# Sending the within-chunk kernel K in two halves, and moving one head's router queries from the start to the second half of slot 1

### What does this kernel compute?

```python
def _s5_mixer(u, h0_re, h0_im, ...):
    bu_re = jnp.einsum('nlgj,gpj->nlgp', uf, bb_re)
    bu_im = jnp.einsum('nlgj,gpj->nlgp', uf, bb_im)
    ...
    _, _, hr, hi = lax.associative_scan(combine, (a_re, a_im, bu_re, bu_im), axis=1)
    y = (jnp.einsum('nlgp,gjp->nlgj', hr, c_re.astype(f32))
         - jnp.einsum('nlgp,gjp->nlgj', hi, c_im.astype(f32))
         + d_skip.astype(f32).reshape(N_GROUPS, GROUP_SIZE) * uf)
    z = jax.nn.gelu(y.reshape(N, L, Dm), approximate=False)
    zz = z @ w_glu.astype(f32)
    out = zz[..., :Dm] * jax.nn.sigmoid(zz[..., Dm:])
    ...

    def one(xb):   # PEER, one block of 128 tokens
        q = (xb @ w_q).astype(jnp.float32).reshape(PEER_BLOCK, PEER_HEADS, 2, PEER_DHALF)
        s = jnp.einsum('bhcd,hcnd->bhcn', q, sk)
        sv, si = lax.top_k(s, PEER_TOPK)
        cand = (sv[:, :, 0, :, None] + sv[:, :, 1, None, :]).reshape(PEER_BLOCK, PEER_HEADS, PEER_TOPK * PEER_TOPK)
        cid = (si[:, :, 0, :, None] * N_KEYS + si[:, :, 1, None, :]).reshape(PEER_BLOCK, PEER_HEADS, PEER_TOPK * PEER_TOPK)
        fv, fi = lax.top_k(cand, PEER_TOPK)
        eid = jnp.take_along_axis(cid, fi, axis=-1)
        g = jax.nn.softmax(fv, axis=-1)
        hpre = jnp.einsum('bd,bhkd->bhk', xb, u_tab[eid])
        a = (jax.nn.gelu(hpre.astype(jnp.float32), approximate=False) * g).astype(xb.dtype)
        return jnp.einsum('bhk,bhkd->bd', a, v_tab[eid])
```

### What does the change do?

In the S5 mixer each half of K is cleared, and its seven shifted copies are sent, as soon as that half is made; the within-chunk rounds run in order 0 to 7 on two semaphores, and all eight are copied out by ScalarE and added by VectorE (before, rounds 0 to 2 stayed in PSUM and the states' part was accumulated onto them).
In the router, the queries of head 1 for tile 1 are both made in row 0 of slot 1 (before, one half was made ahead of the slots), the scores of slot 2 follow at once, and the queries of head 2 lie at rows 8 to 15 of slot 1 instead of rows 0 to 15 in QUERY_AT. The search for slot 2 is at rows 4 to 15 of slot 1, so that its indices are named at row 15 instead of row 13.

```diff
@@ -120,6 +120,7 @@
 QUERY_AT = (0, 2, 4, 6, 10, 12, 14, 15)
+FIRST_QUERY_AT = tuple(range(8, 16))
 GLU_AT = [(j, k) for j in range(2, 10) for k in range(TOPK) if j not in TURNED_IN or k not in QUERY_AT]
@@ -464,7 +465,7 @@
         turned, turned_out = sem("turned"), sem("turned_out")
-        skip_made, k_in, k_ready = sem("skip_made"), sem("k_in"), sem("k_ready")
+        skip_made, k_in, k_ready = sem("skip_made"), [sem(f"k_in{half}") for half in range(2)], sem("k_ready")
         v_ready, v_act = sem("v_ready"), sem("v_act")
@@ -608,10 +609,12 @@
             sp.dma_start(CRAW, io["s5c"]).then_inc(c_in, 16)
-            sp.wait_ge(k_copied, 2)
-            for t in range(Q - 1):
-                sp.wait_ge(zeroed, max(t - 2, 1))
-                sp.dma_start(K[GS * (Q - 1 - t):P, t], K[0:GS * (t + 1), Q - 1]).then_inc(k_in, 16)
+            for half in range(2):
+                sp.wait_ge(k_copied, half + 1)
+                groups = slice(half * PAIRS, (half + 1) * PAIRS)
+                for t in range(Q - 1):
+                    sp.wait_ge(zeroed, max(3 * half + t - 2, 1))
+                    sp.dma_start(K[GS * (Q - 1 - t):P, t, groups], K[0:GS * (t + 1), Q - 1, groups]).then_inc(k_in[half], 16)
             glu = io["w_glu"].rearrange("(k p) n -> p k n", p=P)
@@ -881,13 +884,12 @@
 
-            dve.wait_ge(within_copied, 2 * (PR - 3))
+            dve.wait_ge(within_copied, 2 * PR)
             for r in range(PR):
-                if r >= 3:
-                    dve.wait_ge(y_ready, r + 1)
-                    for g2 in range(2):
-                        kept = within(r)[:, g2]
-                        dve.tensor_tensor(kept, y_bank(r, g2), kept, ALU.add).then_inc(y_added, 1)
+                dve.wait_ge(y_ready, r + 1)
+                for g2 in range(2):
+                    kept = within(r)[:, g2]
+                    dve.tensor_tensor(kept, y_bank(r, g2), kept, ALU.add).then_inc(y_added, 1)
                 if r:
@@ -1156,7 +1158,7 @@
                         halves(j + 2, k - 10)
-                if j < SLOTS - 1 and k == 12:
+                if j < SLOTS - 1 and k == (15 if j == 1 else 12):
                     invert(j + 1)
@@ -1201,22 +1203,18 @@
 
-                if k < 5:
-                    halves(2, k)
-                elif k < 10:
-                    merge(2, k - 5)
-                elif k < 13:
-                    name_experts(2, k - 10)
-                elif k == 13:
+                if 4 <= k < 9:
+                    halves(2, k - 4)
+                elif 9 <= k < 14:
+                    merge(2, k - 9)
+                elif k == 14:
+                    for step in range(3):
+                        name_experts(2, step)
+                elif k == 15:
                     name_experts(2, 3)
                     name_experts(2, 4)
-                elif k == 14:
-                    halves(3, 0)
-                    halves(3, 1)
-                    halves(3, 2)
-                else:
-                    halves(3, 3)
-                    halves(3, 4)
+                    for step in range(5):
+                        halves(3, step)
@@ -1303,8 +1301,8 @@
 
-            for i, r in enumerate(range(3, PR)):
-                act.wait_ge(within_ready, i + 1)
+            for r in range(PR):
+                act.wait_ge(within_ready, r + 1)
                 for g2 in range(2):
@@ -1313,12 +1311,10 @@
             for r in range(PR):
-                act.wait_ge(y_ready, r + 1)
                 for g2 in range(2):
-                    if r >= 3:
-                        act.wait_ge(y_added, 2 * (r - 3) + g2 + 1)
+                    act.wait_ge(y_added, 2 * r + g2 + 1)
                     z = Z[0:NC, :, 8 * GS * r:8 * GS * (r + 1)].rearrange("p t (q g j) -> p g q t j", g=2, j=GS)
-                    act.activation(z[:, g2], within(r)[:, g2] if r >= 3 else y_bank(r, g2), ACT.Gelu).then_inc(y_out, 1)
+                    act.activation(z[:, g2], within(r)[:, g2], ACT.Gelu).then_inc(y_out, 1)
                 if r:
@@ -1597,7 +1593,7 @@
 
-                if k == 9 and j in TURNED_IN:
+                if k == (11 if j == 1 else 9) and j in TURNED_IN:
                     q = TURNED_IN[j]
@@ -1605,11 +1601,11 @@
                     late_copies(LATE_IN[j - 1])
-                if k == 3 and j == 1:
+                if k == 1 and j == 1:
                     sc_copy(2)
-                if k == 6 and 0 < j < SLOTS - 2:
+                if k == (11 if j == 1 else 6) and 0 < j < SLOTS - 2:
                     sc_copy(j + 2)
-                if k == 8 and j < SLOTS - 1:
+                if k == (14 if j == 1 else 8) and j < SLOTS - 1:
                     softmax(j + 1)
@@ -1620,10 +1616,11 @@
                     xt_copy(1)
-                    for q, half in ((0, 0), (0, 1), (1, 0)):
-                        turned_copy_of(q, half, columns(1), 2 * q + half + 5)
+                    for half in range(2):
+                        turned_copy_of(0, half, columns(1), half + 5)
                 if k == 0 and j == 1:
-                    turned_copy_of(1, 1, columns(1), 8)
+                    for half in range(2):
+                        turned_copy_of(1, half, columns(1), half + 7)
                 for step in PLAN.scalar.get((j, k), ()):
@@ -1702,15 +1699,12 @@
                           start=False, stop=True, skip_group_check=True).then_inc(k_ready, 1)
-            pe.wait_ge(k_in, 16 * (Q - 1))
-            pe.wait_ge(k_copied, 2)
-
             def within_chunks(r):
 
-                    mm = pe.matmul(out, U[:, 8 * r + i, :], K[:, :, 8 * r + i, :], start=(i < 2), stop=(r >= 3 and i > 5),
+                    mm = pe.matmul(out, U[:, 8 * r + i, :], K[:, :, 8 * r + i, :], start=(i < 2), stop=(i > 5),
                                    skip_group_check=True)
@@ -1724,21 +1718,24 @@
 
-            for i, r in enumerate(range(3, PR)):
-                if i >= 3:
-                    pe.wait_ge(within_copied, 2 * (i - 2))
+            for r in range(PR):
+                if r == 0:
+                    pe.wait_ge(k_copied, 1)
+                if r % 4 == 0:
+                    pe.wait_ge(k_in[r // 4], 16 * (Q - 1))
+                if r == 1:
+                    pe.wait_ge(k_copied, 2)
+                if r >= 3:
+                    pe.wait_ge(within_copied, 2 * (r - 2))
                 within_chunks(r).then_inc(within_ready, 1)
-            for r in range(3):
-                pe.wait_ge(within_copied, 2 * ((3, 4, 2)[r] + 1))
-                within_chunks(r)
             pe.wait_ge(scanned, 1)
             for r in range(PR):
-                if 3 <= r < 6:
-                    pe.wait_ge(y_out, 2 * (r - 2))
-                if r >= 6:
-                    pe.wait_ge(y_added, 2 * (r - 5))
+                if r >= 3:
+                    pe.wait_ge(y_added, 2 * (r - 2))
+                else:
+                    pe.wait_ge(within_copied, 2 * (7, 8, 6)[r])
                 for i in range(8):
@@ -1746,7 +1743,7 @@
                                        CA[rows, ri, q, 1:Q + 1, :].rearrange("p s j -> p (s j)"),
-                                       start=(r >= 3 and i < 2 and ri == 0), stop=(ri == 1), skip_group_check=True)
+                                       start=(i < 2 and ri == 0), stop=(ri == 1), skip_group_check=True)
                 mm.then_inc(y_ready, 1)
@@ -2009,20 +2006,21 @@
                 if k == 0 and j == 1:
-                    queries(1, 1, columns(1), 7, range(KT))
-                if j in TURNED_IN and k in QUERY_AT:
+                    for half in range(2):
+                        queries(1, half, columns(1), 6 + half, range(KT))
+                    scores(2)
+                places = FIRST_QUERY_AT if j == 1 else QUERY_AT
+                if j in TURNED_IN and k in places:
                     q = TURNED_IN[j]
-                    if k == 0:
+                    if k == places[0]:
                         if q < 8:
                             await_both(pe, "xt", {1: FULL, 2: TILES + 1, 3: TILES + (2 if q < 26 else FULL)}[q // 8])
-                    half, first = divmod(2 * QUERY_AT.index(k), KT)
+                    half, first = divmod(2 * places.index(k), KT)
                     queries(q, half, query_columns(q), turned_before(q, half), range(first, first + 2))
                     late_queries(LATE_IN[j], k)
-                if k == 0 and j == 1:
-                    scores(2)
                 if k == 4 and 0 < j < SLOTS - 2:
@@ -2071,8 +2069,8 @@
             pe.wait_ge(xt_copied, 2)
-            for q, half in ((0, 0), (0, 1), (1, 0)):
-                queries(q, half, columns(1), 2 * q + half + 4, range(KT))
+            for half in range(2):
+                queries(0, half, columns(1), half + 4, range(KT))
             slots()
@@ -2095,11 +2093,13 @@
             pool.memset(K[:, 0:4], 0.0).then_inc(zeroed, 1)
-            pool.wait_ge(k_ready, 2)
-            pool.memset(K[0:SD, 4], 0.0).then_inc(zeroed, 1)
             pool.wait_ge(ca_ready, 2)
```

(8 more changed lines are left out.)

### What does the profiler show before the change?

How to read it: one execution, slowest core, us unless ns; L and a number is a source line. 1 busy time by engine, 2 the same in 40 slices (tenths; PEclk the granted TensorE clock), 3 DMA queues, 4 the chain that set the end, 5 groups by cost and what they waited for, 6 DMA issues and landing times.

```text
span 3401.0 us, 28901 instructions
## 1 busy us (share of the span) xinstructions
PE 2764.3 (81%) x7673; PEld 1318.4 (39%) x7673; DVE 2385.6 (70%) x5418; ACT 942.9 (28%) x2216; POOL 2290.5 (67%) x2319
## 2 busy tenths in 40 slices
PE   4888998967779887886787889888987878788776
PEld 4744443333335443332333445443443323333222
DVE  9755677767677776767777778767776666666664
ACT  5212222222232342212233225322222222222221
POOL 1025777767777677767777777677777677677775
PEclk9798999978889999999989999898999999999999
DMA  2258999999999999999999999999999999999998
GB/s 52 94 206 345 408 409 407 399 401 388 398 409 409 401 380 403 409 409 407 408 394 409 405 403 392 387 409 407 389 402 408 408 410 409 405 410 409 401 408 318
DMA packets 365488, 1286.22 MB, mean 378 GB/s; under 512 B 41784, under 2 KB 45496, under 8 KB 364280
## 3 DMA queue, kind: packets, MB, share of 16 engines
q0 software_dynamic: 331776, 1208.11, 90.1%
q1 hardware_dynamic: 33552, 76.27, 6.2%
HBM read 1279.02 MB, written 3.83 MB: 377 GB/s over the span
## 4 chain that ended last, share of the span: by engine, by line
DMA 32%; POOL 28%; PE 20%; issue 14%; DVE 4%; ACT 2%; SPq 0%; DVEq 0%; ACTq 0%; POOLq 0%
DMA arena<-in_peer_u,eid 18%; POOL arena L2123 14%; DMA arena<-in_peer_v,eid 14%; POOL arena L2110 13%; PE ps L1831 11%; PE ps L1760 2%; PE ps L1788 2%; PE ps L1936 1%; DVE arena L1037 1%; PE ps L1699 1%; DVE arena L1007 1%; DVE arena L712 1%; ACT L1388 1%; PE ps L1713 0%; PE ps L1747 0%
## 5 line engine op out<-in xcount | busy, mean ns | idle before, releaser
L1831 PE MATMUL ps<-arena 128*128 128x512 f32 x4040 | 2038.4, 634 | 509.6 <-DMA arena<-in_peer_v,eid 369.4
L1007 DVE CUSTOM_DVE_ANT_0 arena<-arena,ps 128x1024 f32<-128x1024 f32 x1058 | 1290.2, 1219 | 826.4 <-DMA arena<-in_peer_u,eid 823.8
L2123 POOL DMA_INDIRECT arena<-in_peer_v,eid x1152 | 1131.4, 982 | 513.2 <-issue 272.0
L2110 POOL DMA_INDIRECT arena<-in_peer_u,eid x1152 | 1139.5, 989 | 485.9 <-issue 310.4
L1831 PEld LDWEIGHTS ps<-arena 128*128 128x128 f32 x4040 | 749.7, 199 | 1536.3 <-issue 1095.1
L1401 ACT ACTIVATE arena<-ident,av 128x128 f32<-128x128 f32 x882 | 330.2, 397 | 842.2 <-PE ps L1831 750.9
L1788 PE MATMUL ps<-arena 128*128 128x256 f32 (+2 forms) x1088 | 286.1, 394 | 16.7 <-DMA arena<-in_keys 12.6
L1788 PEld LDWEIGHTS ps<-arena 128*128 128x128 f32 x1088 | 203.8, 200 | 158.5 <-issue 130.1
L1029 DVE SCALAR_TENSOR_TENSOR arena<-arena,av 128x1024 f32<-128x1024 f32 x142 | 182.4, 1285 | 34.6 <-DMA arena<-in_peer_v,eid 28.8
L1372 ACT COPY arena<-ps 128x256 f32<-128x256 f32 x72 | 26.8, 372 | 500.3 <-PE ps L1816 500.3
L1760 PE MATMUL ps<-arena 128*128 128x512 f32 (+1 forms) x320 | 156.5, 611 | 0.8 <-ACT arena L575 0.8
(11 more groups left out here) (221 smaller groups left out, 1903.5 us busy)
## 6 DMA issues: line engine op xcount, KB each, us to landing
arena<-in_peer_wq SPq DMA_DIRECT2D x14, 2048.0 KB, 18.7
arena<-in_peer_u,eid POOLq DMA_INDIRECT x1152, 11.2
arena<-in_peer_v,eid POOLq DMA_INDIRECT x1152, 11.1
arena<-in_w_glu SPq DMA_DIRECT2D x2, 4096.0 KB, 14.5
arena<-in_w_q SPq DMA_DIRECT2D x2, 4096.0 KB, 24.8
arena<-in_w_o SPq DMA_DIRECT2D x2, 4096.0 KB, 24.2
arena<-in_keys SPq DMA_DIRECT2D x16, 256.0 KB, 20.5
arena<-in_x SPq DMA_DIRECT2D x10, 256.0 KB, 20.4
```

The costliest lines, as they stand in the source:

```text
L1007: dve.tensor_tensor_reduce(UROWS[:, g % RING, :], UROWS[:, g % RING, :], x, 1.0, 0.0, ALU.mult, ALU.add, hp[:, j % 2, k:k + 1]).then_inc(d ...
L1831: mm = pe.matmul(ps[:, half, :], DIAG[:, (PE_DONE[j] + i) % 4, :], VROWS[:, g % RING, half * 512:(half + 1) * 512], start=(s.first and i = ...
L2110: pool.indirect_dma_start(UROWS[:, g % RING, :], None, io[f"peer_u{SLOT[j].layer}"], bass.IndirectOffsetOnAxis(ap=eid[:, j % 4, k:k + 1], ...
L2123: pool.indirect_dma_start(VROWS[:, g % RING, :], None, io[f"peer_v{SLOT[j].layer}"], bass.IndirectOffsetOnAxis(ap=eid[:, j % 4, k:k + 1], ...
```

### What were the times without the change?

| what | value |
|---|---|
| time, median of 3 runs (lowest to highest) | 3400.89 us (3393.39 to 3409.49) |
| profiled execution: own time / span | 3402.79 us / 3401.0 us |
| busy share of the span: TensorE / VectorE / ScalarE / GpSimd | 81% / 70% / 28% / 67% |
| gathers (software DMA queue) | 1208.11 MB, 90.1% of the 16 DMA engines |
| DMA rate from 300 to 500 us, in stretches of 20 to 50 us | 406 to 409 GB/s |
| one dot product with U rows on VectorE (page, line 1007) | 1.219 us |
| one gather, issue to landing (page, median, U rows) | 11.2 us |
| one load of WQ, issue to landing (page, median) | 18.7 us |

### What did the forecast say?

Behind the start, gathers filling the DMA engines (about 409 GB/s) were taken as the bound, so gains at the start move everything. Router net 6 to 7 us plus mixer about 0.5 us: 7 us faster, 3394 us, range 3383 to 3404 us.

### Faster or slower?

The kernel needs nearly the same time, 0.19% less.

The kernel takes 3395.58 us (median of 20 runs, 3393.14 to 3400.39) against 3401.06 us (median of 20) for the kernel before: ratio 0.9981, 95% interval 0.9973 to 0.9989. That is 5.5 us, 0.19% faster. The profiled execution has a span of 3394.3 us (before: 3401.0).

The account below looks back on a forecast made before the run.

Parts of the forecast that it names:

- The sum: Whole kernel: 7 us faster, 3394 us, below half a per cent, range 3383 to 3404 us; chance 0.88 within 0.5%.
- The router: Router, slots 1 and 2: transfers won by overlapping gathers and weight load, less the late-index gap, net about 6 to 7 us.
- The mixer: Mixer: within-chunk rounds start 12.27 us earlier, at most 3.7 us are free, about 0.5 us is left after the additions.
- Router, what is won: Router, slot 1: the 18.20 us without gathers goes; two windows lack 2.6 and 8.9 us of transfer, 11.5 in all.
- Router, what is given back: Router, slot 2's start: indices come only behind slot 1's last dot product, leaving some 4 to 5 us without transfers.
- The way to the other side: Router, slot 1: weights land well after row 8, TensorE stalls, late indices add their gap; near 3405 us, no separate chance.

### Why was the prediction right?

**The main cause.** The kernel is 5.5 us faster (3395.58 against 3401.06 us, ratio 0.9981, interval 0.9973 to 0.9989), and the larger part comes from the router: with its part alone the kernel took 3397.61 against 3401.18 us (ratio 0.9989, interval 0.9980 to 0.9998). Before, in slot 1, the scores of slot 2 stood behind TensorE's wait for the load of head 2's weights; VectorE's search for slot 2 needs the scores, and its dot products, which free the buffers for U rows, came behind the search, so that GpSimd issued no gather for 18.20 us, until a dot product released it. With the scores first that wait goes. The rest comes from the mixer, 3399.21 against 3401.18 us with its part alone, and there the interval (0.9984 to 1.0004) holds no difference too. The two differences, 3.6 and 2.0 us, add up to the whole, 5.5 us, but each is known to some 3 us only.

**The sum.** It was 3394 us, between 3383 and 3404, and the measured 3395.58 lies within, 1.6 us off. That it is so close is in part luck, since two terms were off in opposite directions. The router was put at 6 to 7 us, and it gave 3.6 (in the trace of the whole change too, where the last gather, counted from the first, gather 0, is 3.6 us earlier). The mixer was put at 0.5 us, and in that trace gather 0 came 2.1 us earlier, more than half of it by the clock and not by the mixer's own path.

**Router, what is won.** The prediction read it from the transfers and not from the wait of 18 us: 11.5 us lacked between 260 and 300 us against a rate of 409 GB/s. The next empty stretch of the DMA engines begins after the change at 298.35 us, so what was won is read up to there. Windows (length, busy time by engine, granted clock, DMA share, GB/s) before, then after:

```profile
280.00:298.35 18.35, 18.35 (x54) 10.63 (x54) 14.96 (x43) 4.31 (x12) 10.35 (x11) 0.92 0.60 209
...
280.00:298.35 18.35, 12.60 (x32) 6.78 (x31) 10.29 (x24) 0.46 (x2) 6.56 (x8) 0.81 1.03 406
298.35:320.00 21.65, 20.28 (x59) 11.21 (x60) 12.75 (x40) 8.40 (x20) 14.58 (x14) 1.00 0.74 254
```

From 260 to 280 us it is 405 instead of 356 GB/s, from 280 to 298.35 us 406 instead of 209. That is 49 GB/s x 20 us + 197 GB/s x 18.35 us = 4.6 MB, or 11.2 us at 409 GB/s. This step held; the issue times alone (16.4 us won by the gather that before came at 302.57 us) would have promised too much.

**Router, what is given back.** The prediction named the mechanism, the indices of slot 2 behind the last dot product of slot 1, and put it at 4 to 5 us. This is the term that was mis-sized. DMA rates in 40 slices of 0.65 us from 286 to 312 us, after the change:

```profile
DMA  9999999999999999998300001096987989999898
GB/s 406 416 403 410 410 410 422 410 410 410 403 416 403 410 410 403 410 416 359 145 32 0 0 0 25 0 126 183 391 246 271 303 271 353 347 378 391 359 384 328
```

The engines run dry for some 4.6 us (seven slices from 298.4 us, 145 GB/s down to 0 and 25), and then come back slowly, at 126 to 391 GB/s for 9 us. From 298.35 to 320 us the kernel moves 254 GB/s, before 409: (409 - 254) GB/s x 21.65 us = 3.4 MB, or 8.2 us. The estimate had the length of the empty stretch right and left out the climb. 11.2 us won and 8.2 us given back leave 3.0 us, near the 3.6 us by the gathers. VectorE's timeline shows the stretch itself:

```profile
297.82 0.69 DVE L985 TENSOR_TENSOR arena<-ab,iota 128x512 f32<-128x512 uint32 x1
298.55 0.69 DVE L715 TENSOR_TENSOR arena<-arena,topi 128x512 f32<-128x512 f32 x1
299.16 1.21 DVE L1009 CUSTOM_DVE_ANT_0 arena<-arena,ps 128x1024 f32<-128x1024 f32 x1
300.30 0.08 DVE L1009 DVE_READ_ACCUMULATOR2_ANT hp<- 128x1 f32 x1
300.30 0.68 DVE L990 TENSOR_REDUCE picked<-arena 128x32 f32<-128x512 f32 x1
301.01 0.17 DVE L994 SCALAR_TENSOR_TENSOR eid<-picked 128x16 uint32<-128x16 f32 x1
...
306.34 1.23 DVE L1009 CUSTOM_DVE_ANT_0 arena<-arena 128x1024 f32<-128x1024 f32 x1 [2.34 <-DMA arena<-in_peer_u,eid]
```

The last dot product of slot 1 (L1009, 299.16) has no idle time in front of it, so it stood behind the first naming steps of row 14. The indices (L994) end at 301.18, GpSimd issues the gather at 301.45, and its dot product can start at 306.34. With the indices named two rows earlier and all else as in the change, the kernel took 3389.75 against 3401.38 us (ratio 0.9963, interval 0.9950 to 0.9975), GpSimd's wait for them fell from 8.41 to 3.69 us, and from 298.35 to 320 us it moved 367 instead of 254 GB/s, which is 6.0 of the 8.2 us. So the late naming is shown to cost about 6 us of the whole change: counted from gather 0 the last gather comes 5.8 us earlier without it, and the kernel is 11.6 us faster than before instead of 5.5. Some 1.6 us of this are lost in the first eight gathers of slot 2 (11.87 us after, 10.27 before), beside two issues that took 1.95 and 1.85 us instead of 0.94; with the early naming there is no such issue in that place. Why they took so long was not tried.

**The way to the other side.** The prediction saw a second wait at row 8, the weights landing late beside the gathers. The wait came, 5.25 us. The weights (2 MB) landed 18.9 us behind their issue, and the keys (256 KB), whose landing the code awaits together with them, 21.5 us behind theirs, at 286.9 us; the products start at 287.02. Before it was 10.6 and 12.0 us, with no new gather issued beside the load from 266.8 us on. The queries don't read the keys, so the last 3 us of the wait come from awaiting both. The Trainium skill, page "DMA: Bandwidth & Descriptors", section "Issuing engines are not separate DMA queues", says that transfers run on the same 16 engines and interleave whichever engine starts them; the durations agree. But the wait cost nothing that shows. With the queries moved on to rows 12 to 15 TensorE did not wait there, GpSimd's wait for the indices grew from 8.41 to 11.90 us instead, and the kernel took 3395.31 against 3401.38 us (ratio 0.9986, interval 0.9977 to 0.9995), no better than the whole change. The last index sets the next gather, and it hangs on VectorE and on the last U rows of slot 1: their gather was issued at 286.52 us and landed at 298.91, and the last dot product starts at 299.16.

**Mixer.** The within-chunk rounds start 12.5 us earlier (111.89 for 124.39 us), and it is worth little, as predicted: the scan ends at 137.2 us as before, the states' rounds start 3.55 us earlier, and VectorE's step behind the scan holds the first addition to 141.62 us. The first Gelu starts at 142.34 us; before it was 142.89. Behind each round TensorE transposes its result; the last of these transposing products starts at 162.29 instead of 163.20 us. The rows, the first two of before, the last of after:

```profile
142.89 1.08 ACT L1321 ACTIVATE arena<-ps 72x512 f32<-72x512 f32 x2 [4.83 <-PE ps L1747]
...
163.20 1.12 PE L1723 MATMUL ps<-ident,arena 72*128 72x72 f32 x8 [2.03 <-ACT arena L575]
...
162.29 0.70 PE L1717 MATMUL ps<-ident,arena 72*128 72x72 f32 x8 [1.92 <-ACT arena L576]
```

So 0.55 us are won at the first Gelu and 0.9 us at the rounds' end; in the four other traces with this mixer it is 0.4 to 0.65 us there. The prediction's 0.5 us holds for this path.

What was not foreseen is the clock. TensorE, idle for 8.74 us, starts the states' rounds at the lower one. In windows of 5 us after (length, busy time by engine, granted clock, DMA share, GB/s):

```profile
125.00:130.00 5.00, 3.54 (x33) 3.31 (x31) 4.80 (x10) 3.53 (x7) 0.00 (x0) 1.00 0.00 0
130.00:135.00 5.00, 0.00 (x0) 0.00 (x0) 4.83 (x10) 0.95 (x1) 0.00 (x0) 0.56 0.00 0
135.00:140.00 5.00, 2.71 (x26) 2.72 (x28) 4.86 (x8) 0.00 (x0) 0.00 (x0) 0.50 0.00 0
140.00:145.00 5.00, 4.17 (x63) 3.86 (x62) 4.49 (x9) 2.66 (x5) 0.00 (x0) 0.91 0.48 136
```

The granted clock falls from 1.00 to 0.50, 2.4 to 1.2 GHz, in the idle stretch; before, with TensorE busy from 124.39 us on, it was 1.00 from 130 to 145 us. The first 64 of these products took 3.77 us before and 5.50 us after. The Trainium skill, page "TensorE: Matmul & The Clock Gate", section "Part 1: The HAM clock gate", says that "the default state is throttled, and activity releases the throttle"; these windows agree. In the four other traces with this mixer they took 6.18 to 6.60 us, and there the rounds' end was 0.3 to 0.5 us less early than after the change.

The rest of the 2.1 us at gather 0 is the clock behind the rounds. The last transposing products took 0.70 instead of 1.12 us, so that the gated unit's products start at 163.79 instead of 165.13 us, and these 80 products took 36.27 us with the whole change, at a clock of 0.68 from 165 to 170 us, and 37.05 us before, at 0.50. With the mixer's part alone they took 37.60 us at 0.50, and gather 0 was 0.35 us early; in another run of that part, with the same work on other values, they took 36.00 us at 0.78, and it was 1.85 us early. With the whole change and the indices named early, or the queries moved on, they took 37.63 and 37.38 us, and gather 0 was 0.5 and 0.6 us early. So of five traces with this mixer three have gather 0 early by 0.35 to 0.6 us, about the predicted 0.5, and two by about 2 us, those in which the clock rose sooner. Whether the change itself makes it rise sooner more often stays open, and that 2 us belong to the mixer is not shown by the times.

### What carries over to other kernels?

Where gathers fill the DMA engines, price a removed wait by the transfers that lack in its stretch, not by the length of the wait: here 18 us of waiting were 11.2 us of transfer. Then look for what the moved work feeds: the next unit's indices must be named while gathers of this one are still in flight, and a gap in the stream costs its empty stretch and the climb behind it (4.6 us empty were 8.2 us of transfer here). A wait of another engine just ahead of that point may cost nothing, and removing the wait shows it. And where a gain is below a few us, compare several traces: one execution's clock can make it or hide it.

### What was not expected of the hardware?

The time of 80 equal products (128x512) lay between 36.00 and 37.63 us in the traces, with no change to them, by how soon the clock went from 0.50 to 1.00 at their start (0.78 against 0.50 in the window from 165 to 170 us). That spread is larger than what the mixer's own path won.

Behind an empty stretch the DMA engines moved 126 to 391 GB/s for 9 us, although GpSimd issued its first gathers of 512 KB there every 1.24 us, which is 423 GB/s. Two later issues in this stretch took 1.95 and 1.85 us instead of 0.94, so that the first eight come to 1.48 us each, 353 GB/s; part of the climb is thus issue. Such long issues are not bound to an empty stretch: 65 of the 2304 before and 76 after take over 1.5 us.
